# Block sums of a seven-product feed-forward: from GpSimd to accumulating transfers and VectorE

**Profile.** One profiled execution on the slowest core, in us unless ns is written; L12 is line 12 of the kernel. 1 busy time (PEld: TensorE's weight loads), 2 busy tenths in 40 slices (PEclk: granted clock), 3 DMA queues, 4 the chain that ended last, 5 costly groups with the idle time before them and its releaser, 6 DMA issues.

```text
span 1846.1 us, 24446 instructions
## 1 busy us (share of the span) xinstructions
PE 1789.2 (97%) x9432; PEld 1493.3 (81%) x9432; DVE 1220.4 (66%) x1359; ACT 826.0 (45%) x1000; POOL 550.5 (30%) x551
## 2 busy tenths in 40 slices
PE   4999999999999999999899999999999999999998
PEld 3888888877888687887899998887888877888877
DVE  6556657566889997547888873368772467456452
ACT  3222223247566865326655552256232546234351
POOL 0411111041899641002655630041203921301000
PEclk8999999999999999999999999999999999999999
DMA  8466656464333233443323334365813332552411
GB/s 326 160 189 196 184 169 205 149 207 140 100 104 124 101 128 137 137 146 116 115 92 113 95 101 132 94 199 197 185 47 128 121 97 94 137 173 91 148 46 46
DMA packets 202616, 252.27 MB, mean 137 GB/s; under 512 B 6075, under 2 KB 180955, under 8 KB 200219
## 3 DMA queue, kind: packets, MB, share of 16 engines
q1 hardware_dynamic: 183595, 171.27, 29.0%
q0 software_dynamic: 13904, 55.62, 10.4%
q10 hardware_dynamic: 5024, 24.12, 3.5%
HBM read 229.49 MB, written 21.50 MB: 136 GB/s over the span
## 4 chain that ended last, share of the span: by engine, by line
PE 71%; POOL 8%; issue 8%; DVE 7%; ACT 3%; DMA 2%; SPq 1%; DVEq 0%; POOLq 0%; ACTq 0%
PE ps L2562 23%; PE ps L2761 12%; PE ps L2628 11%; POOL conv_out L548 6%; PE ps L2777 4%; PE ps L2592 3%; PE ps L3013 2%; PE ps L2959 2%; PE ps L3174 2%; PE ps L3092 2%; POOL squares_sum L529 2%; DVE w_lo L1448 1%; DMA w_raw<-in_ffn_w_gate 1%; PE ps L3024 1%; DVE b_lo L1625 1%
## 5 line engine op out<-in xcount | busy, mean ns | idle before, releaser
L1448 DVE TENSOR_TENSOR w_lo<-w_raw,w_hi 128x2048 fp32r<-128x2048 f32 x136 | 317.1, 2332 | 324.0 <-ACT w_hi L695 321.7
L695 ACT ACTIVATE w_hi<-w_raw 128x2048 fp32r<-128x2048 f32 x134 | 256.3, 1913 | 531.6 <-PE ps L2562 189.2
L2562 PE MATMUL ps<-u_hi,w_hi 128*128 128x512 f32 x656 | 257.9, 393 | 0.2 <-DVE w_lo L1448 0.2
L2562 PE MATMUL ps<-u_hi,w_lo 128*128 128x512 f32 x656 | 255.3, 389 | 0.0
L2562 PE MATMUL ps<-u_lo,w_hi 128*128 128x512 f32 x656 | 255.3, 389 | 0.0
L548 POOL TENSOR_TENSOR conv_out<-conv_out,conv_tap 128x512 f32<-128x512 f32 x106 | 168.8, 1592 | 65.2 <-ACT conv_tap L1002 50.5
L2562 PEld LDWEIGHTS ps<-u_hi,w_hi 128*128 128x128 f32 x656 | 123.2, 188 | 27.4 <-issue 1.3
L2562 PEld LDWEIGHTS ps<-u_lo,w_hi 128*128 128x128 f32 x656 | 123.2, 188 | 26.2 <-issue 1.0
L2562 PEld LDWEIGHTS ps<-u_hi,w_lo 128*128 128x128 f32 x656 | 123.2, 188 | 25.7
L2628 PE MATMUL ps<-hid_hi,w_hi 128*128 128x512 f32 x352 | 138.8, 394 | 0.7 <-DVE hid_lo L1597 0.7
L2628 PE MATMUL ps<-hid_hi,w_lo 128*128 128x512 f32 x352 | 137.1, 390 | 0.0
(11 more groups left out here) (600 smaller groups left out, 4279.8 us busy)
## 6 DMA issues: line engine op xcount, KB each, us to landing
w_raw<-in_w_in SPq DMA_DIRECT2D x44, 1024.0 KB, 5.2
ada_raw<-in_ada_w POOLq DMA_DIRECT2D x56, 512.0 KB, 4.9
w_raw<-in_ffn_w_gate SPq DMA_DIRECT2D x22, 1024.0 KB, 5.5
w_raw<-in_ffn_w_up SPq DMA_DIRECT2D x22, 1024.0 KB, 5.2
w_raw<-in_ffn_w_down SPq DMA_DIRECT2D x32, 704.0 KB, 4.6
ada_first<-in_ada_w SPq DMA_DIRECT2D x8, 1024.0 KB, 14.3
w_raw<-in_w_out SPq DMA_DIRECT2D x8, 1024.0 KB, 5.0
w_raw<-in_xa_wk SPq DMA_DIRECT2D x4, 1024.0 KB, 5.1
```

Source lines behind the costliest of these rows:

```text
L695: A(WHI[:, slot], WRAW[:, slot], ACT.Copy).then_inc(s["w_hi"], 1)
L1448: V.tensor_tensor(WLO[:, slot], WRAW[:, slot], WHI[:, slot].bitcast(F32), ALU.subtract).then_inc(s["w_lo"], 1)
L2562: ins = M(PS[:, 2 * j + t, 0:n], w[:, j, at_:at_ + P], a[:, k, 0:n], start=(k == 0 and q == 0), stop=(k == KT - 1 and q == 2))
```

**Timings so far.**

| what | value |
|---|---|
| median of 3 runs | 1848.44 us |
| profiled execution, its time | 1847.85 us |
| profiled execution, its span | 1846.1 us |
| mean granted TensorE clock | 0.993 |
| TensorE (PE) busy, whole span | 1789.2 us (97%) |
| VectorE (DVE) busy, whole span | 1220.4 us (66%) |
| ScalarE (ACT) busy, whole span | 826.0 us (45%) |
| GpSimd (POOL) busy, whole span | 550.5 us (30%) |
| PE busy in 890 to 910 us (start of the units) | 15.06 of 20.00 us |
| PE busy in 1000 to 1050 us (middle of the units) | 48.71 of 50.00 us |

**Task.**

```python
def swiglu(u, w_gate, w_up, w_down):
    return (jax.nn.silu(u @ w_gate) * (u @ w_up)) @ w_down

        # first_block, after the mixing stage
        x = layer_norm(DEEPNORM_ALPHA * x + (1 + g2[:, None, :]) * (merged @ mix_w_out), ln2_g, ln2_b)
        u = modulate(x, sh3, sc3)
        y = swiglu(u, ffn2_w_gate, ffn2_w_up, ffn2_w_down)
        x = layer_norm(DEEPNORM_ALPHA * x + FFN_RES_WEIGHT * (1 + g3[:, None, :]) * y, ln3_g, ln3_b)
```

**Change tried.**

1. GpSimd makes no sums any more. The differences t1 = B12 - B11 and t3 = B22 - B12 are replaced by the sums t1 = B11 + B12 and t3 = B22 + B12: SyncE copies the blocks B11 and B22 of the weights from HBM into a double-buffered tile, and then two transfers issued by GpSimd with an adding write bring B12 onto each. (Other signs make up for it: in the sums of the activations, in two output copies with scale -1, and in two additions that become subtractions.)
2. VectorE makes t2 and t4, one addition of 128x512 each.
3. VectorE splits the next unit's lower weight row (`lo_b2`) after the addition `add_c22` instead of before it.
4. The hidden rows stay in float32 where their low part will stand and are split in place, so that each pair has a buffer of its own.
5. The residual is stored unscaled, as soon as the modulation has read it, and scaled after it is loaded again, in the down projection.
6. The splits of the down projections' weights take the 1408 columns in use, not 2048. Some semaphores are merged.

```diff
@@ SyncE, loads of ffn2
-                        if n >= 4:
-                            sp.wait_ge(*raw_made(4, n - 4))
-                        load(n % 2, None, CB[ph] + n - 1, wk8((wg, wu)[n % 2])[:, :, n // 2 * 256:n // 2 * 256 + 256])
+                        w = wk8((wg, wu)[n % 2])[:, :, n // 2 * 256:n // 2 * 256 + 256]
+                        u = n - 2
+                        if u >= 2:
+                            sp.wait_ge(*raw_made(4, u - 2))
+                        load(n % 2, None, CB[ph] + n - 1, w)
+                        if u >= 0:
+                            if u >= 2:
+                                sp.wait_ge(*lo_made("t3", u - 2))
+                            else:
+                                sp.wait_ge(s["xn_ready"], 24)
+                            sp.dma_start(T13[:, u % 2, 0], w[:, 0:4, 0:P]).then_inc(t_init[u % 2], 16)
+                            sp.dma_start(T13[:, u % 2, 1], w[:, 4:8, P:2 * P]).then_inc(t_init[u % 2], 16)
@@ GpSimd
-            pool.wait_ge(s["y_ready"], 16)
+            pool.wait_ge(s["ut_ready"], 24)
+            pool.wait_ge(s["uh_ready"], 24)
             pool.dma_start(x_dram, X[:]).then_inc(s["x_store"], 16)
+            def block_sum(u):
+                pool.wait_ge(t_init[u % 2], 32 * (u // 2 + 1))
+                if u:
+                    pool.wait_ge(*sum_loaded(u - 1))
+                w = wk8(I[("ffn2_w_gate", "ffn2_w_up")[u % 2]])[:, 0:4, (u // 2 + 1) * 256 + P:(u // 2 + 2) * 256]
+                for h in range(2):
+                    pool.dma_start(T13[:, u % 2, h], w, accum_op=ALU.add).then_inc(s["t_acc"], 16)
+            block_sum(0)
             for u in range(UNITS):
-                nc.gpsimd.tensor_tensor(TW12[:, 0], raw[:, 0:4, P:2 * P], raw[:, 0:4, 0:P], ALU.subtract).then_inc(s["t_raw"], 1)
-                nc.gpsimd.tensor_tensor(TW12[:, 1], raw[:, 4:8, P:2 * P], TW12[:, 0], ALU.subtract).then_inc(s["t_raw"], 1)
-                nc.gpsimd.tensor_tensor(TW34[:, 0], raw[:, 4:8, P:2 * P], raw[:, 0:4, P:2 * P], ALU.subtract).then_inc(s["t_raw"], 1)
-                nc.gpsimd.tensor_tensor(TW34[:, 1], raw[:, 4:8, 0:P], TW12[:, 1], ALU.subtract).then_inc(s["t_raw"], 1)
+                if u + 1 < UNITS:
+                    block_sum(u + 1)
@@ ScalarE
             def hi_t1(u):
-                act.wait_ge(*raw_made(1, u))
+                act.wait_ge(*sum_loaded(u))
...
-                A(T1H[:], TW12[:, 0], ACT.Copy).then_inc(s["block_hi"], 1)
+                A(T1H[:], T13[:, u % 2, 0], ACT.Copy).then_inc(s["block_hi"], 1)
@@ ScalarE, down2
-                    split_only(ph, 4, 3)
+                    hi_step(ph, 0, 4, 0)
+                    act.wait_ge(s["x_reload"], 16)
+                    for f in range(KT):
+                        residual_in(4, f)
@@ VectorE
+            def make_t2(u):
+                dve.wait_ge(*unit_load(u))
+                dve.wait_ge(*sum_loaded(u))
...
+                V.tensor_tensor(T2F[:], unit_raw(u)[:, 4:8, P:2 * P], T13[:, u % 2, 0], ALU.add).then_inc(s["t_raw"], 1)
+            def make_t4(u):
+                dve.wait_ge(*raw_made(2, u))
...
+                V.tensor_tensor(T4F[:], unit_raw(u)[:, 4:8, 0:P], T2F[:], ALU.add).then_inc(s["t_raw"], 1)
                 for u in range(UNITS):
                     v = u + 1
                     if v < UNITS:
+                        make_t2(v)
                         lo_b11(v)
                         lo_t1(v)
                     lo_t4(u)
...
                     add_c12(u)
+                    if v < UNITS:
+                        make_t4(v)
                     if u and u % 2 == 0:
                         hidden_lo(u // 2)
                     add_c11(u)
-                    if v < UNITS:
-                        lo_b2(v)
                     if u % 2:
                         hidden_c11(u)
                     add_c22(u)
+                    if v < UNITS:
+                        lo_b2(v)
```

More of the change, by code:

```diff
@@ L142, in build_program @@
         T4H, T4L = at("t4_hi", 22, [P, 4, P], F32R), at("t4_lo", 30, [P, 4, P], F32R)
-        TW12 = at("t1_t2", T0 + 8, [P, 2, 4, P])
-        TW34 = at("t3_t4", 44, [P, 2, 4, P])
+        T13 = at("t1_t3", T0 + 4, [P, 2, 2, 4, P])
+        T2F = at("t2", 44, [P, 4, P])
+        T4F = at("t4", 46, [P, 4, P])
+        HLF = at("hid_lo_f32", H0 + 44, [P, FT, L])
+        HF2 = at("hid_f32_last", T0 + 4, [P, 2, L])
+        hid_rows = lambda i: HLF[:, 2 * i:2 * i + 2] if i < 10 else HF2[:]
         UF = at("u_rows_f32", H0 + 48, [P, KT, L])
@@ L313, in build_program @@
                  "v_ready k_store rec x_store x_reload rope_load rope rope_act swap_ready qk_ready gate_mm sgs_store "
-                 "sc_mm sc_ready pv_mm o_ready rsq rvar rroot yf_load2 rn rh rl mb_load mb_ready mb_used ca_step "
-                 "y_mm y_gelu y_store yf_load sgs_load yh2 yl2 gsig gz gzn zh zl mem_load "
+                 "sc_mm sc_ready pv_mm o_ready rsq rvar rroot yf_load2 rn part_hi part_lo mb_load mb_ready mb_used ca_step "
+                 "y_mm y_gelu y_store yf_load sgs_load gsig gz gzn mem_load "
                  "mem_ss pair_step mem_scaled mem_t mf_ready kv_store kv_load s_mm smax_ready exp_done "
-                 "s_sum p_scaled p_t pt_ready o_mm oh ol xrow_ready row_sum row_ss or_ready out_store "
+                 "s_sum p_scaled p_t pt_ready o_mm xrow_ready row_sum row_ss or_ready out_store "
                  "consts_load dec_load0 dec_load1 s5_made "
-                 "t_raw block_hi block_lo prod half_out half_sum").split()
+                 "t_raw t_init0 t_init1 t_acc block_hi block_lo prod half_out half_sum").split()
         s = {n: ctx.enter_context(nc.semaphore(n)) for n in names}
@@ L328, in build_program @@
         col = lambda name, f: PR[:, COL[name] + f:COL[name] + f + 1]
+        columns_used = lambda ph, i, j: CH if ph not in ("down1", "down2") or (isinstance(i, int) and i == 3 and j >= 2) else 11 * P
         unit_chunk = lambda u: CB["ffn2"] + 2 + u
@@ L331, in build_program @@
         unit_raw = lambda u: WRAW[:, u % 2].rearrange("p (k n) -> p k n", n=2 * P)
+        unit_out = lambda u: hid_rows(u // 2 + 1) if u % 2 else SIL[:]
         unit_done = lambda u: (s["mm"], unit_chunk(u) + 1)
@@ L335, in build_program @@
         UB2 = UB["ffn2"] + 1
-        HI_ORDER = [("s1", 0), ("b11", 0), ("t1", 0), ("t2", 0), ("s2", 0), ("s3", 0), ("s4", 0)]
-        LO_ORDER = [("s1", 0), ("b11", 0), ("t1", 0), ("t2", 0), ("s2", 0), ("s4", 0), ("s3", 0), ("t3", 0)]
+        HI_ORDER = [(x, 0) for x in ("s1", "b11", "t1", "s2", "s3", "t2", "s4", "t3")]
+        LO_ORDER = [(x, 0) for x in ("s1", "b11", "t1", "s2", "s3", "t2", "s4", "t3")]
         for u in range(UNITS):
             made = [("b11", u + 1), ("t1", u + 1), ("t4", u), ("t2", u + 1), ("t3", u + 1)]
-            HI_ORDER += made[:1] + [("t3", 0)] * (u == 0) + made[1:]
+            HI_ORDER += made
             LO_ORDER += made
@@ L343, in build_program @@
         lo_made = lambda what, u: (s["block_lo"], [x for x in LO_ORDER if x[1] < UNITS].index((what, u)) + 1)
-        raw_made = lambda n, u: (s["t_raw"], 4 * u + n)
+        raw_made = lambda n, u: (s["t_raw"], 2 * u + (1 if n == 2 else 2))
+        t_init = (s["t_init0"], s["t_init1"])
+        sum_loaded = lambda u: (s["t_acc"], 32 * (u + 1))
         OUTS = (("p1", "p5", "u2", "silu_c11", "silu_row"), ("p1", "p5", "u2"))
@@ L689, in _, with hi @@
             A = nc.scalar.activation
-            def hi(slot, half, n):
+            def hi(slot, half, n, used):
                 act.wait_ge(w_load[slot], 16 * (half + 1))
                 act.wait_ge(s["mm"], n - 1)
-                A(WHI[:, slot], WRAW[:, slot], ACT.Copy).then_inc(s["w_hi"], 1)
+                A(WHI[:, slot, 0:used], WRAW[:, slot, 0:used], ACT.Copy).then_inc(s["w_hi"], 1)
             def hi_step(ph, i, m, j):
                 b = CB[ph]
-                hi(j % 2, b // 2 + (m // 2) * i + j // 2 + 1, b + m * i + (j + 2))
+                hi(j % 2, b // 2 + (m // 2) * i + j // 2 + 1, b + m * i + (j + 2), columns_used(ph, i, j))
             def ln_squares(c, src, first, last):
@@ L743, in ln_modulate_hi @@
                 act.dma_start(ka_dram[:, half], KAS[:, half]).then_inc(s["kv_store"], 16)
-                for f in range(KT):
-                    residual_in(f)
+                if ph == "wka":
+                    for f in range(KT):
+                        residual_in(at_, f)
             def modulate_hi(call, scale, shift, src=X, ready=None):
@@ L776, in sum_hi @@
             def sum_hi(n, dst):
-                act.wait_ge(s["half_sum"], n + 1)
+                act.wait_ge(s["half_sum"], (1, 3, 2, 4)[n])
                 A(dst, SF[:, n], ACT.Copy).then_inc(s["block_hi"], 1)
@@ L794, in hi_t2 @@
                     act.wait_ge(*product_done(u - 1, 3))
-                A(T2H[:], TW12[:, 1], ACT.Copy).then_inc(s["block_hi"], 1)
+                A(T2H[:], T2F[:], ACT.Copy).then_inc(s["block_hi"], 1)
             def hi_b2(u):
```

(120 more changed lines are left out.)

46 lines of the change are left out of this document (11 added, 35 removed).

**Predicted.** The prediction took TensorE, with small holes, to bound the twenty units. It summed 1848.4 - 7.5 (hole per pair) - 2 (start of the units) = 1839 us, all else nothing, range 1834 to 1853.

**After the run.** The kernel now needs 2.9% more time.

The changed kernel took 1901.45 us (median of 4 runs, 1897.3 to 1905.17) against 1848.57 us: a ratio of 1.0286, 95% interval 1.0265 to 1.0308. The prediction was 1839 us, with a range of 1834 to 1853.

What follows compares the result with a forecast made beforehand.

Steps and rivals of the forecast that it cites:

- The hole once per pair of units: Middle of the units: TensorE's 0.81 us wait for VectorE's addition closes in nine or ten pairs, gaining 7 to 8 us.
- The start of the units: First units: the residual's store leaves about 6 us earlier, so the split of s2 is held back less; 2 us gained.
- The residual's scaling in the down projection: Down projection: the moved scaling fits where ScalarE idles over 5 us before each chunk; no effect on the time.
- VectorE's load: Units: VectorE gains two additions per unit, about 0.7 us each, and loses about as much stretching; no effect.
- The transfers fit: Units: load, copy and accumulation take an estimated 13 us, against about 15 us before VectorE and ScalarE stop for the sum.
- The way to the other side: Units: adding transfers take some 4 us longer, each unit waits about 1 us, about 1860 us; slower by over 0.2%: 0.18.

**Why the prediction was wrong.**

The main cause: the change puts t1 and t3 at the end of a chain of transfers that is issued too late for its length, so in 12 to 14 of the twenty units ScalarE and VectorE wait for a sum, and TensorE behind them about once in two units. A unit's two copies stand in SyncE's queue behind that unit's 1 MB load. The load waits for VectorE's split of the lower weight row two units before, the copies for its split of t3, and both splits come at the end of a unit's work. From there the sum took 18.3 us (load issued at 1026.72, sum landed at 1045.0), with units of 10.8 us before (216.94 us over 20). With the two sums made by GpSimd again and the rest of the change kept, the kernel took 1840.62 us instead of 1901.45. With all transfers kept and only the copies issued one load earlier, into a third slot, it took 1847.11.

- **The hole once per pair of units, 7 to 8 us to gain:** right. The prediction had TensorE wait 0.81 us for an addition behind a split of the lower weight row. With GpSimd's sums and the new order TensorE is busy for all of 50.00 us in the middle of the units (48.71 before). Its waits for these additions fall from 8.4 us to 0.9, and the kernel is 6.9 us faster than before (ratio 0.9963, 0.9949 to 0.9977).
- **The start of the units, 2 us to gain:** wrong. The residual's store left at 874.55 instead of 881.55 us, but TensorE then waited 4.6 us for the split of s4, which the new order makes later. With GpSimd's sums TensorE was busy for 15.33 us of 890 to 910, against 15.06 before.
- **The residual's scaling in the down projection and VectorE's load, nothing:** right. The 155 us behind the units have 151.61 us of matmuls after and 152.03 before. VectorE was busy for 161.77 us in the units against 188.70, in spite of two more additions per unit; it lost more stretching than it gained work.
- **The transfers fit, 13 us needed and 15 left:** the step that failed, in both terms. Needed were 18.3 us in the unit followed here: the copies landed 10.5 us after the load left, and the two additions 7.4 us after the first was issued, with 0.4 us between. In the eleven other units in which ScalarE waited it was 15.7 to 22.3 us up to the sum's first use. An addition lands later than a plain write: with the same transfers writing plainly the kernel took 1868.78 us, in one run. And VectorE and ScalarE had no 15 us. The prediction doesn't say from which instruction it counted. In the run with GpSimd's sums, which has the same order of work, 10.1 us lie between the end of the t3 split that frees a slot (1006.91) and VectorE's first use of that slot's next sum (1016.99). TensorE had work for 4.3 us more (VectorE stopped at 1027.85, TensorE at 1032.16), some 14 us in all against the 18.3. The change also puts the split of the lower weight row, on which the load hangs, behind one more addition of 0.41 us; no run put it back, so what that costs is not shown.
- **The way to the other side, 1860 us if the transfers take 4 us longer:** the right mechanism, with an overrun of 5 us, but with too small a price. It left out that the late sums make the next transfers late, since slots and buffers come free by the same splits: two units took about 26 us instead of 21.7. It also left out that TensorE was slower after it had stood still: of the 53.1 us, 34.6 are more standing and 18.5 are longer matmuls, at a granted clock of 0.89 instead of 1.00.

The other causes considered for the loss don't account for it. A third slot alone changed nothing (1903.51 us), because the copy still stood behind the same load. Throughput over a unit was not short, though the DMA engines were full within a burst (a share of 1.05 from 1027 to 1037 us): with the copies a load earlier the DMA engines were busy at 0.86 over the units, against 0.71 in the changed kernel, and the time was that of the kernel before (ratio 0.9996). The order in one queue alone was worth 46 us: with the copies ahead of their own load instead of behind it, and only two slots, the kernel took 1855.67 us. The Trainium skill (DMA: Bandwidth & Descriptors, Queues, rings and completion order) says that on each DMA engine "descriptors are consumed in ring order"; the runs agree, with copies landing in 3.3 us ahead of the load and 6.0 to 7.4 behind it, though they did not try the copies in another queue.

**What to carry to other kernels.**

A chain of transfers is priced from the semaphore that lets its first member go to the use of its last: each landing, each issue, and what stands ahead of it in the same queue. Find that semaphore in the program, with the change's own reordering taken in; a buffer more helps nothing while the transfer that would fill it stands behind another buffer's load. Where several transfers share a queue, put first the one that is waited for soonest, if the other has time to spare: here the 1 MB load did.

**What the hardware showed beyond that.**

- An adding transfer of 256 KB in runs of 512 bytes was some 500 packets, took GpSimd 1.28 us or more to issue and landed 5.6 to 6.0 us after; the same without the addition was 78 packets, 0.75 us and 3.4 to 4.8 us. The Trainium skill (DMA: Bandwidth & Descriptors, SWDGE vs HWDGE vs iDMA) lets only GpSimd issue an adding transfer; no run here tried another engine.
- VectorE's split of 128x1024 took 1.93 us on average beside GpSimd's four sums per unit, 1.68 beside two and 1.22 beside none. The Trainium skill (SBUF — State Buffer, Who interferes with whom) has a VectorE instruction with two SBUF inputs contend with a GpSimd instruction that reads SBUF; the three traces agree.
- After standing still for 6.5 us TensorE came back at 0.21 us per matmul of 256 columns instead of 0.12, and the granted clock of the 8 us from 1037 was 0.71, so part of that time was at the lower of its two levels (1.2 GHz, 0.5 of full speed).
